# One store per tile of expert rows instead of four, in a two-block transformer kernel

## The chip, the cores and the metric

The kernel runs on one core of one Trainium2 chip. The metric is the device time of one execution in microseconds (us), lower being better. Three runs of the kernel before gave 2915.06, 2917.82 and 2921.65 us; the median is 2917.82 us. The engines named below are TensorE (PE, with its weight loads as PEld), VectorE (DVE), ScalarE (ACT), GpSimd (POOL) and SyncE (SP). SP, ACT and POOL also issue DMAs; in the profile their queues are SPq, ACTq and POOLq. The core has 16 DMA engines that carry out what all three issue.

## The reference

Two transformer blocks run one after the other on 256 tokens of 2048 features. The change touches only the end of the second block, a mixture of experts with 32 experts of width 256, of which each token takes two:

```python
def hierarchical_moe(h, w_group, b_group, w_route, b_route, w_gate, w_up, w_down):
    ...
    top_val, top_idx = lax.top_k(e_logits, TOP_K)
    weights = jax.nn.softmax(top_val, axis=-1) * p_group
    ...
    def expert_block(args):
        xb, e = args
        act = jax.nn.silu(xb @ w_gate[e]) * (xb @ w_up[e])
        return act @ w_down[e]

    ys = lax.map(expert_block, (xs, block_e)).reshape(capacity, d)
    picked = ys[slot].reshape(n, TOP_K, d)
    return jnp.einsum('nkd,nk->nd', picked, weights.astype(picked.dtype))
```

The block then returns `x + gate2 * m`, with `m` the result of this function.

## The kernel before

The first block, the feed-forward layer and the second block's mixer take the first 2250 us or so. They are not touched. The rest is routing and then the function `experts` (from line 2547), from about 2340 us to the end.

`experts` works on 48 tiles (`MOE_TILES`) of 32 rows (`ROWS`). A tile is up to 32 (token, expert) pairs of one expert. The weights of an expert are three units of 2 MB: two for the gate and up projections, one for the down projection. The tiles come in 16 rounds of three: the two regular tiles of two experts, and between them a spare tile for the rows of an expert that has more than 32. SP loads the units of the regular tiles (L2529); POOL loads the units of a spare tile (L2533) under a condition that is false when the spare tile is empty, so that an empty spare tile moves no bytes. The buffer `moe_raw` has two slots of three units. A new load into a slot waits until TensorE has used what stood there (`free`, `used_up`, `used_down`).

For each tile TensorE multiplies (`up`, L2605), folds the partial sums (L2616), and multiplies down (`down`, L2628) into a PSUM bank of 128 partitions x 512. Its 128 partitions are four strips of 32: strip q holds the tile's 32 rows, columns 512q to 512q + 511. VectorE multiplies the bank by the gate into one of eight staging buffers (`take`, L2732, `STAGED` = 8). ACT then stores the staged tile to the array `expert_rows` in DRAM, 1536 rows of 2048 columns (`store`, L2674 to L2679), with one DMA per strip, so four per tile and 192 in all. Each of them adds 16 to the semaphore `stored` of that staging buffer.

What waits for the stores: `take` of tile n waits for the stores of tile n - 8, which had the same staging buffer; and after the last tile POOL waits for all stores (L2753) and then gathers the rows of each token with four indirect DMAs (L2756). VectorE adds them to `x` with the routing weights (L2766), and SP writes the result.

ACT does its work in program order: for each tile `silu` of the tile before, `part` of this one, for some tiles a `spread`, and then the store of the tile two before. VectorE's order is `hidden`, `spread` or `places` for some tiles, and `take` of the tile before. `down` of tile n waits for `take` of tile n - 2.

Of the kernel before, what the change touches and what calls it, by code (L numbers as in the profile page):

```python
# [22 lines left out]
COLS = 512  # L23
# [18 lines left out]
ROWS = 32  # L42
MOE_TILES = EXPERTS + (2 * T - EXPERTS) // ROWS + 1
# [2504 lines left out]
def experts(nc, k, io, e, x, xn_hi, xn_lo, sorting, scale, shift, gate_rows):  # L2548
# [3 lines left out]
    def summed(tile):  # L2552
        return bank(k, tile % 2)

    def folds(tile):
        return bank(k, 2 + tile % 2)[:, 0:4 * ROWS].rearrange("p (a c n) -> p a c n", a=2, c=2)

    def outs(tile):
        return bank(k, 4 + tile % 2)

    def gathers(piece):
        return bank(k, 6 + piece % 2).rearrange("p (c n) -> p c n", c=4)

    def strip(n):
        return slice(ROWS * n, ROWS * n + ROWS)
    with nc.Block(no_gpsimd_drain=True) as block:
        @block.sync
        def _(sp):
            for n in range(3, MOE_TILES):
                if n % 3 != 1:  # L2570
                    for u in range(e.UNITS):
                        e.free(sp, n - 2 if n % 3 == 0 else n - 3, u)
                        e.load(sp, n, u)
# [76 lines left out]
        @block.scalar  # L2650
        def _(act):
            def spread(piece):
                act.wait_ge(e.gathered, piece + 1)
                quad, g = piece // 4, piece % 4
                if quad >= 2:
                    act.wait_ge(e.used_up, 8 * (quad - 1))
                for c in range(4):
                    n = 4 * g + c
                    act.activation(e.x_t[:, quad % 2, n, :], gathers(piece)[:, c, :], ACT.Identity, scale=scale(n),
                                   bias=shift(n)).then_inc(e.x_act, 1)  # L2660

            def silu(tile):
                act.wait_ge(e.folded, tile + 1)
                if tile >= 2:
                    act.wait_ge(e.hid_done, tile - 1)
                act.activation(e.silu[:, tile % 2], folds(tile)[:, 0], ACT.Silu).then_inc(e.silu_done, 1)

            def part(tile):
                act.wait_ge(e.used_up, 2 * tile + 2)
                if tile >= 2:  # L2670
                    act.wait_ge(e.folded, tile - 1)
                act.activation(e.part[:, tile % 2], summed(tile), ACT.Copy).then_inc(e.parts, 1)

            def store(tile):  # L2674
                act.wait_ge(e.y_done, tile + 1)
                at = ROWS * Sorting.ORDER[tile]
                for q in range(4):
                    act.dma_start(io["rows"][at:at + ROWS, q * COLS:(q + 1) * COLS], e.stage[strip(q), tile % e.STAGED])\  # L2678
                       .then_inc(e.stored[tile % e.STAGED], 16)  # L2679
            for g in (0, 2):  # L2680
                spread(g)
            for tile in range(MOE_TILES):
                if tile:
                    silu(tile - 1)
                part(tile)
                if tile % 2 == 0 and tile + 4 < MOE_TILES:
                    spread(tile + 4)
                if tile >= 2:
                    store(tile - 2)
            silu(MOE_TILES - 1)  # L2690
            store(MOE_TILES - 2)
            store(MOE_TILES - 1)

        @block.vector
        def _(dve):
            s.eng = dve

            def places(quad):
                if quad >= 2:
                    dve.wait_ge(e.gathered, 4 * (quad - 1))  # L2700
                own = sorting.of("slot")[:, quad * P:(quad + 1) * P]
                for t in range(TT):
                    s.step(dve.tensor_scalar(e.place[:, quad % 2, t, :], own, sorting.slot[:, t, 0:1], None, ALU.is_equal))
                s.settle()
                for t in range(TT):
                    rows = e.place[:, quad % 2, t, :]
                    ins = dve.scalar_tensor_tensor(rows, own, sorting.slot[:, t, 1:2], rows.bitcast(F32), ALU.is_equal, ALU.add)  # L2707
                    if t == 0:
                        s.step(ins)
                ins.then_inc(e.staged, 1)  # L2710

            def spread(piece):
                dve.wait_ge(e.gathered, piece + 1)
                quad, g = piece // 4, piece % 4
                if quad >= 2:
                    dve.wait_ge(e.used_up, 8 * (quad - 1))
                for c in range(4):
                    n = 4 * g + c
                    dve.tensor_scalar(e.x_t[:, quad % 2, n, :], gathers(piece)[:, c, :], scale(n), shift(n), ALU.mult, ALU.add)\
                       .then_inc(e.x_dve, 1)  # L2720

            def hidden(tile):
                dve.wait_ge(e.silu_done, tile + 1)
                if tile >= 2:
                    dve.wait_ge(e.used_down, tile - 1)
                dve.tensor_tensor(e.hid[:, tile % 2], e.silu[:, tile % 2], folds(tile)[:, 1], ALU.mult).then_inc(e.hid_done, 1)

            def take(tile):
                dve.wait_ge(e.used_down, tile + 1)
                if tile >= e.STAGED:  # L2730
                    dve.wait_ge(e.stored[tile % e.STAGED], 64 * (tile // e.STAGED))
                dve.tensor_tensor(e.stage[:, tile % e.STAGED], outs(tile), gate_rows[:], ALU.mult).then_inc(e.y_done, 1)  # L2732
            places(0)
            places(1)
            for g in (1, 3):
                spread(g)
            for tile in range(MOE_TILES):
                if tile:
                    hidden(tile - 1)
                if tile % 2 and tile + 4 < MOE_TILES:  # L2740
                    spread(tile + 4)
                if tile % 4 == 0 and tile // 4 + 2 < quads:
                    places(tile // 4 + 2)
                if tile:
                    take(tile - 1)
            hidden(MOE_TILES - 1)
            take(MOE_TILES - 1)
    rows = [[e.raw[:, 0, c, t * D:(t + 1) * D] for c in range(2)] for t in range(TT)]
    with nc.Block(no_gpsimd_drain=True) as block:
        @block.gpsimd  # L2750
        def _(pool):
            for n in range(e.STAGED):
                pool.wait_ge(e.stored[n], 64 * len(range(n, MOE_TILES, e.STAGED)))  # L2753
            for t in range(TT):
                for c in range(2):
                    pool.indirect_dma_start(rows[t][c], None, io["rows"],  # L2756
                                            bass.IndirectOffsetOnAxis(ap=sorting.row[:, t, c:c + 1], axis=0))\
                        .then_inc(e.row_in[2 * t + c], 16)

        @block.vector  # L2760
        def _(dve):
            s.eng = dve
            for t in range(TT):
                for c in range(2):
                    dve.wait_ge(e.row_in[2 * t + c], 16)
                    ins = dve.scalar_tensor_tensor(x[:, t, :], rows[t][c], sorting.weight[:, t, c:c + 1], x[:, t, :],  # L2766
                                                   ALU.mult, ALU.add)
                    if c == 0:
                        s.step(ins)
                        s.settle()  # L2770
                ins.then_inc(k.out_ready, 1)

        @block.sync
        def _(sp):
            for t in range(TT):
                sp.wait_ge(k.out_ready, t + 1)
                sp.dma_start(io["out"][t * P:(t + 1) * P, :], x[:, t, :]).then_inc(k.out_written, 16)
            sp.wait_ge(k.out_written, 16 * TT)
# [362 lines left out]
```

## Time and profile before

| | |
|---|---|
| time, median of 3 runs | 2917.82 us |
| the profiled execution | 2915.06 us, of which the span is 2913.4 us |
| mean granted TensorE clock | 0.897 |
| TensorE busy | 2432.8 us (84% of the span) |
| VectorE busy | 1146.2 us (39%) |
| ScalarE busy | 810.1 us (28%) |
| bytes moved by DMA | 610.14 MB in 61371 packets |
| issues of the changed store | 192 of 64 KB |

The span is the time from the first to the last instruction in the trace; the execution's own time is 1.66 us longer. The page gives each engine's busy time over the whole span, but the kernel is a row of stages with different limits, so for a change that touches one stage the numbers of that stage count. The page's second section cuts the span into 40 slices of 72.8 us and shows each engine's busy share in tenths. The third counts the DMA packets of each queue: q1 carries what SP issues, q10 what ACT issues, q0 what POOL issues, and its last column is the time of the packets as a share of the time of all 16 DMA engines.

### The profile page before, as it was taken

The numbers are of one execution on the slowest core, as the hardware profiler recorded it, in microseconds if no ns is written. First come the engines' busy times: TensorE is split into PE (matmuls) and PEld (weight loads), VectorE is DVE, ScalarE is ACT, GpSimd is POOL, SyncE is SP. The second block draws the span as 40 slices with busy tenths as digits, with TensorE's granted clock in tenths as the row PEclk, the third lists the DMA queues.
The fourth block names the chain that finished last, engine by engine and source line by source line (L and its number), as shares of the span: only waits on it lengthen the run. The fifth ranks groups of instructions, "written<-read, shape, count | busy, mean of one in ns | idle before, by whom it ended". The sixth has DMA issues, their size and how long they took to land. (4 is left out here: it accounts for less than half of the span.)

```text
span 2913.4 us, 42630 instructions
## 1 busy us (share of the span) xinstructions
PE 2432.8 (84%) x18072; PEld 1896.7 (65%) x18072; DVE 1146.2 (39%) x1421; ACT 810.1 (28%) x995; POOL 10.7 (0%) x56
## 2 busy tenths in 40 slices
PE   5998769977888978699999999987928466888895
PEld 5995559944876865499999989966723432344342
DVE  4753445543453410345555555554442211111112
ACT  3443223312212321244344344334310211111110
POOL 0000000000000000000000000000000000000000
PEclk8998889988886989899999999998969577899987
DMA  4447542476114432255555554524410479999998
GB/s 184 195 188 298 223 174 116 173 288 282 60 60 174 173 120 82 102 184 187 188 190 180 195 189 177 199 77 181 184 47 0 189 297 382 386 427 427 427 417 354
DMA packets 61371, 610.14 MB, mean 209 GB/s; under 512 B 8850, under 2 KB 9234, under 8 KB 16146
## 3 DMA queue, kind: packets, MB, share of 16 engines
q1 hardware_dynamic: 50114, 572.03, 49.3%
q0 software_dynamic: 1872, 23.07, 1.9%
q10 hardware_dynamic: 9216, 12.60, 1.2%
q8 instruction: 130, 2.13, 0.3%
q14 instruction: 39, 0.32, 0.0%
HBM read 674.76 MB, written 14.68 MB: 237 GB/s over the span
## 5 line engine op out<-in xcount | busy, mean ns | idle before, releaser
L1883 DVE TENSOR_TENSOR ffn_w_lo<-ffn_raw,ffn_w_hi 128x2048 fp32r<-128x2048 f32 x128 | 293.1, 2291 | 234.6 <-ACT ffn_w_hi L1876 234.6
L1876 ACT ACTIVATE ffn_w_hi<-ffn_raw 128x2048 fp32r<-128x2048 f32 x128 | 244.9, 1914 | 360.6 <-PE psum L1915 355.8
L1913 PE MATMUL psum<-u_hi,ffn_w_hi 128*128 128x256 f32 x1024 | 291.1, 284 | 15.1 <-DVE ffn_w_lo L1883 14.0
L2605 PE MATMUL psum<-moe_raw,moe_x_t 128*32 128x512 f32 x1536 | 217.3, 690 | 88.3 <-DMA moe_raw<-in_moe 86.5
L1914 PE MATMUL psum<-u_lo,ffn_w_hi 128*128 128x256 f32 x1024 | 290.8, 284 | 0.0
L1915 PE MATMUL psum<-u_hi,ffn_w_lo 128*128 128x256 f32 x1024 | 290.8, 284 | 0.0
L1913 PEld LDWEIGHTS psum<-u_hi,ffn_w_hi 128*128 128x128 f32 x1024 | 197.7, 193 | 16.0 <-DVE ffn_w_lo L1883 14.2
L1913 PE MATMUL psum<-ffn_w_hi,ffn_hid_hi 128*128 128x512 f32 x512 | 199.4, 389 | 0.0
L1914 PE MATMUL psum<-ffn_w_lo,ffn_hid_hi 128*128 128x512 f32 x512 | 199.4, 389 | 0.0
L1915 PE MATMUL psum<-ffn_w_hi,ffn_hid_lo 128*128 128x512 f32 x512 | 199.2, 389 | 0.0
L1914 PEld LDWEIGHTS psum<-u_lo,ffn_w_hi 128*128 128x128 f32 x1024 | 197.6, 193 | 0.5
L1915 PEld LDWEIGHTS psum<-u_hi,ffn_w_lo 128*128 128x128 f32 x1024 | 197.6, 193 | 0.0
L2605 PEld LDWEIGHTS psum<-moe_raw,moe_x_t 128*32 128x32 f32 x1536 | 49.3, 120 | 197.4 <-issue 168.5
L295 PE MATMUL psum<-dn_u_hi,dn_w_hi 128*128 128x256 f32 x512 | 146.0, 285 | 15.2 <-DVE dn_w_lo L284 15.2
L296 PE MATMUL psum<-dn_u_lo,dn_w_hi 128*128 128x256 f32 x512 | 145.7, 285 | 0.0
L297 PE MATMUL psum<-dn_u_hi,dn_w_lo 128*128 128x256 f32 x512 | 145.7, 285 | 0.0
L609 PE MATMUL psum<-ring,c_pad 128*32 128x512 f32 x768 | 115.6, 754 | 20.4 <-ACT mod_all L626 16.1
L295 PE MATMUL psum<-rw_u_hi,rw_w_hi 128*128 128x256 f32 x384 | 109.7, 286 | 11.6 <-DVE rw_w_lo L284 11.6
L2628 PE MATMUL psum<-moe_raw,moe_hid 128*32 128x512 f32 x768 | 98.5, 633 | 19.3 <-issue 13.8
L296 PE MATMUL psum<-rw_u_lo,rw_w_hi 128*128 128x256 f32 x384 | 109.5, 285 | 0.0
L297 PE MATMUL psum<-rw_u_hi,rw_w_lo 128*128 128x256 f32 x384 | 109.5, 285 | 0.0
L295 PEld LDWEIGHTS psum<-dn_u_hi,dn_w_hi 128*128 128x128 f32 x512 | 99.2, 194 | 15.3 <-DVE dn_w_lo L284 15.3
(539 smaller groups left out, 4373.5 us busy)
## 6 DMA issues: line engine op xcount, KB each, us to landing
ring<-in_stream SPq DMA_DIRECT2D x107, 2048.0 KB, 11.0
moe_raw<-in_moe SPq DMA_DIRECT2D x96, 2048.0 KB, 18.3
ffn_raw<-in_ffn SPq DMA_DIRECT2D x128, 1024.0 KB, 4.8
moe_raw<-in_moe POOLq DMA_DIRECT2D x48, 2048.0 KB
expert_rows<-moe_stage ACTq DMA_DIRECT2D x192, 64.0 KB, 8.2
x<-in_x SPq DMA_DIRECT2D x2, 1024.0 KB, 7.5
mem<-in_mem SPq DMA_DIRECT2D x2, 1024.0 KB, 14.7
out<-x SPq DMA_DIRECT2D x2, 1024.0 KB, 4.4
```

The lines of the kernel that those rows point to most:

```text
L295: pe.matmul(out, hi, self.u_hi[:, chunk, :], start=chunk == 0, stop=False)
L296: pe.matmul(out, hi, self.u_lo[:, chunk, :], start=False, stop=False)
L297: mm = pe.matmul(out, lo, self.u_hi[:, chunk, :], start=False, stop=chunk == KC - 1)
L609: mm = pe.matmul(self.k.psum[32 * q:32 * q + 32, b, :], self.c_pad[:, UNIT_KC * half + c, :], self.k.ring[:, slot, c, :], start=half == 0 ...
L1876: act.activation(self.w_hi[:, number % self.HIGHS], self.raw[:, number % self.RAWS], ACT.Copy)\
L1883: dve.tensor_tensor(self.w_lo[:, number % self.LOWS], self.raw[:, number % self.RAWS], self.w_hi[:, number % self.HIGHS].bitcast(F32), ALU ...
L1913: pe.matmul(out, lhs[0], rhs[0], start=start, stop=False)
L1914: pe.matmul(out, lhs[0], rhs[1], start=False, stop=False)
L1915: return pe.matmul(out, lhs[1], rhs[0], start=False, stop=stop)
L2605: mm = pe.matmul(summed(tile)[strip(q), :], e.x_t[:, tile // 4 % 2, UNIT_KC * u + c, strip(tile % 4)], w[:, c * COLS:(c + 1) * COLS], star ...
L2628: mm = pe.matmul(outs(tile)[strip(q), :], e.hid[:, tile % 2, c, :], w[:, c * D + q * COLS:c * D + (q + 1) * COLS], start=c == 0, stop=c == 1)
```

## The change

The four DMAs of `store` become one. The staged tile, all 128 partitions, is the source. The destination is the tile's 32 rows seen as a block of three dimensions with the strip first: 4 strips, then 32 rows, then 512 columns. A store now adds 16 to its semaphore in place of four times 16, so the three places that count change from 64 to 16 per tile. The bytes, the places that they go to, and everything else stay.

```diff
             def store(tile):
                 act.wait_ge(e.y_done, tile + 1)
                 at = ROWS * Sorting.ORDER[tile]
-                for q in range(4):
-                    act.dma_start(io["rows"][at:at + ROWS, q * COLS:(q + 1) * COLS], e.stage[strip(q), tile % e.STAGED])\
-                       .then_inc(e.stored[tile % e.STAGED], 16)
+                rows = io["rows"][at:at + ROWS, :].rearrange("r (q n) -> q r n", q=4)
+                act.dma_start(rows, e.stage[:, tile % e.STAGED]).then_inc(e.stored[tile % e.STAGED], 16)
...
                 if tile >= e.STAGED:
-                    dve.wait_ge(e.stored[tile % e.STAGED], 64 * (tile // e.STAGED))
+                    dve.wait_ge(e.stored[tile % e.STAGED], 16 * (tile // e.STAGED))
...
             for n in range(e.STAGED):
-                pool.wait_ge(e.stored[n], 64 * len(range(n, MOE_TILES, e.STAGED)))
+                pool.wait_ge(e.stored[n], 16 * len(range(n, MOE_TILES, e.STAGED)))
```

On ACT's queue, in the middle of `experts`, the program before has these rows for two tiles in a row (the last number of a row is the size of what it writes; the wait is named in brackets):

```order
L2666 ACTIVATE moe_silu<-psum 128x64 [waits moe_hid_done,moe_folded]
L2672 ACTIVATE moe_part<-psum 128x512 [waits moe_folded,moe_used_up]
L2678 DMA expert_rows<-moe_stage 32x512 [waits moe_y_done]
L2678 DMA expert_rows<-moe_stage 32x512 x3
L2666 ACTIVATE moe_silu<-psum 128x64 [waits moe_hid_done,moe_folded]
L2672 ACTIVATE moe_part<-psum 128x512 [waits moe_folded,moe_used_up]
```

and the changed program these:

```order
L2666 ACTIVATE moe_silu<-psum 128x64 [waits moe_hid_done,moe_folded]
L2672 ACTIVATE moe_part<-psum 128x512 [waits moe_folded,moe_used_up]
L2678 DMA expert_rows<-moe_stage 4x32x512 [waits moe_y_done]
L2666 ACTIVATE moe_silu<-psum 128x64 [waits moe_hid_done,moe_folded]
L2672 ACTIVATE moe_part<-psum 128x512 [waits moe_folded,moe_used_up]
```

Four rows of 32x512 became one of 4x32x512, at the same place with the same wait; nothing else moved. At the end of the stage, ACT's rows for the last two tiles were before:

```order
L2666 ACTIVATE moe_silu<-psum 128x64 [waits moe_hid_done,moe_folded]
L2678 DMA expert_rows<-moe_stage 32x512 [waits moe_y_done]
L2678 DMA expert_rows<-moe_stage 32x512 x3
L2678 DMA expert_rows<-moe_stage 32x512 [waits moe_y_done]
L2678 DMA expert_rows<-moe_stage 32x512 x3
```

and are now:

```order
L2666 ACTIVATE moe_silu<-psum 128x64 [waits moe_hid_done,moe_folded]
L2678 DMA expert_rows<-moe_stage 4x32x512 [waits moe_y_done] x2
```

Eight issues became two. The instructions of TensorE, VectorE, GpSimd and SP are the same and in the same order.

## Rows read from the trace of the kernel before

**Rows 1.** The page, section 2: DMA share in tenths, 40 slices of 72.8 us.
```profile
DMA  4447542476114432255555554524410479999998
```

**Rows 2.** Stretches of the experts' stage: busy time (count) by engine, clock, DMA share, GB/s.
```profile
2340.00:2368.00 28.00, 22.77 (x171) 10.77 (x163) 2.50 (x7) 5.03 (x10) 1.80 (x3) 0.87 0.83 329
2368.00:2500.00 132.00, 83.74 (x596) 37.26 (x598) 14.77 (x40) 14.08 (x36) 3.26 (x8) 0.78 0.87 358
2500.00:2880.00 380.00, 328.89 (x2572) 154.68 (x2564) 63.82 (x169) 53.62 (x136) 1.63 (x37) 0.91 1.01 426
2880.00:2893.00 13.00, 6.84 (x59) 2.48 (x58) 1.82 (x4) 1.04 (x3) 0.02 (x1) 1.00 0.55 194
```

**Rows 3.** The chain that ended last, 2525 to 2600 us: start, length, what.
```profile
2528.82 20.97 DMA moe_raw<-in_moe
...
2560.18 20.82 DMA moe_raw<-in_moe
...
2591.39 20.86 DMA moe_raw<-in_moe
```

**Rows 4.** DMA queues, 2500 to 2880 us: packets, MB, share of 16 engines; then issues.
```profile
q1 hardware_dynamic: 10435, 151.87, 93.9%
q10 hardware_dynamic: 6908, 9.45, 6.7%
...
expert_rows<-moe_stage ACTq DMA_DIRECT2D x145, 64.0 KB, 8.5
```

**Rows 5.** DMA over the whole span: queues, then issues: count, KB each, median to landing.
```profile
q1 hardware_dynamic: 50114, 572.03, 49.3%
...
q10 hardware_dynamic: 9216, 12.60, 1.2%
...
ring<-in_stream SPq DMA_DIRECT2D x107, 2048.0 KB, 11.0
moe_raw<-in_moe SPq DMA_DIRECT2D x96, 2048.0 KB, 18.3
ffn_raw<-in_ffn SPq DMA_DIRECT2D x128, 1024.0 KB, 4.8
...
expert_rows<-moe_stage ACTq DMA_DIRECT2D x192, 64.0 KB, 8.2
x<-in_x SPq DMA_DIRECT2D x2, 1024.0 KB, 7.5
mem<-in_mem SPq DMA_DIRECT2D x2, 1024.0 KB, 14.7
out<-x SPq DMA_DIRECT2D x2, 1024.0 KB, 4.4
rw_ar<-in_lora SPq DMA_DIRECT2D x1, 1536.0 KB
...
b_route<-in_b_route SPq DMA_DIRECT2D x1, 0.1 KB
```

**Rows 6.** DMA issues of the store, 2368 to 2500 us.
```profile
expert_rows<-moe_stage ACTq DMA_DIRECT2D x36, 64.0 KB, 8.0
```

**Rows 7.** Line 2678: duration min/median/max in ns; then its time to landing.
```profile
L2678 ACTq DMA_DIRECT2D expert_rows<-moe_stage x192: 308/442/1574, 2368.4 to 2890.4; - x192
...
DMA to landing us min/median/max: 1.6/8.2/17.0
```

**Rows 8.** Who waited for whom, 2250 to 2914 us: total, times, longest.
```profile
ACT moe_silu L2666 <- PE psum L2616: 330.6, 48, 16.7
```

**Rows 9.** The end of the stage, in order of time: start, length, instruction [idle before].
```profile
2880.95 1.92 PE L2605 MATMUL psum<-moe_raw,moe_x_t 128*32 128x512 f32 x16 [0.69 <-DMA moe_raw<-in_moe]
...
2885.88 4.96 ACTq L2678 DMA_DIRECT2D expert_rows<-moe_stage  x8
...
2888.38 0.69 DVE L2732 TENSOR_TENSOR moe_stage<-psum,gate_rows 128x512 f32<-128x512 f32 x1 [2.05 <-PE psum L2628]
2892.98 0.98 POOL L2756 DMA_INDIRECT moe_raw<-expert_rows,row_of  x1 [14.69 <-DMA expert_rows<-moe_stage]
```

## The prediction

> **What bounds the kernel now.** Only the last stage is touched, so I looked first for where it stands and what limits it. In the page's slices the DMA share goes to nine tenths from the 33rd slice and stays there until the last, which is the experts' stage [rows 1]. The stretches say it more closely: from 2368 to 2500 us the share is 0.87, from 2500 to 2880 us it is 1.01 at 426 GB/s, and from 2880 to 2893 us 0.55 [rows 2]. A share of 1.01 means that no DMA engine has a gap. The chain of waits confirms it: in each round of three tiles one entry of about 21 us waits for weights, and from one to the next are 31.4 and 31.2 us [rows 3]. TensorE's clock is no bound there (granted 0.91, waits for weights in every round).
>
> What fills a round of 31.3 us? SP's queue takes 93.9% and ACT's stores take 6.7% of 380 us [rows 4]: 356.8 and 25.5 us of every DMA engine. The 145 store issues of that stretch are 36.25 tiles, so one tile's stores cost each of the 16 engines 25.5 / 36.25 = 0.70 us. The stores are small, but they lie on the resource that sets the end, as long as it has no gap.
>
> **What the change does to the packets.** The important question is how many DMA engines one issue is spread over, and the trace lets a reader count it. A store before has 32 rows of 2 KB. 192 issues made 9216 packets [rows 5], which is 192 x (32 + 16): 32 data packets and 16 completions. For SP's queue: 107 + 96 + 128 + 2 + 2 + 2 issues, and 11 single ones of which the first stands in the rows, are 348 issues of 128 partitions. 348 x (128 + 16) = 50112. The 349th, `b_route`, has one row. The queue's total is 50114 [rows 5], so that issue had one data packet and one completion, not sixteen. So in this kernel an issue with 32 or 128 leading rows is completed by 16 engines and one with a leading 1 by a single engine: the spread follows the leading count of the shape. The new store's source leads with 128 partitions, but its destination was rearranged to lead with q, a count of 4. No issue of the kernel before leads with 4. Between its nearest rows (1 gives 1; 32 gives 16) I take that 4 gives 4: each of four engines gets one strip of 32 packets, and the other twelve get nothing. I also take that they are the same four each time, as 48 issues of one shape differ in nothing but their addresses.
>
> The Trainium skill has a rule for exactly this, in "DMA: Bandwidth & Descriptors", section "Why a DMA increments its semaphore by 16 and not by 1": the engines used are the largest number up to 16 that divides the slowest dimension of both sides, and for SP and ACT they are always the lowest-numbered ones. By that rule 4 and 128 give four, the same four each time. The counts of 50114 and 9216 packets agree with it at 1, 32 and 128; no row shows it at 4, nor which engines they are.
>
> **The cost, step by step.** Per tile and DMA engine, before: 8 data packets and 4 completions, 0.70 us. By bytes alone it would be less: SP's queue moves 151.87 MB / 16 = 9.49 MB per engine in 356.8 us, 26.6 GB/s; a tile's 262 KB over 16 engines is 16.4 KB, 0.62 us. The remaining 0.08 us I split by number of packets, 0.055 to the data. So the data is 0.67 us. After, on four engines: four times the data, 2.70 us, and one completion (0.01 us). Extra on each of the four: 2.71 - 0.70 = 2.0 us per tile (bounds 4 x 0.62 - 0.70 = 1.8 and 4 x 0.70 - 0.70 = 2.1). Weight loads are spread over all 16 and complete when the last engine is done, so they go at the pace of these four.
> - Steady stretch, 2500 to 2880 us: 36.25 tiles x 2.0 = +72.5 us. Nothing hides it: the share is 1.01. A round becomes 31.3 + 6.0 = 37.3 us.
> - 2368 to 2500 us: 36 issues are 9 tiles [rows 6], +18 us of work on four engines. The engines have gaps of 0.13 x 132 = 17.2 us there. Staged tiles wait in eight buffers, so a store may be late and run in a gap. I let the gaps take 17: +1 us.
> - The tail: about 3 tiles, +6 us of work, against 0.45 x 13 = 5.9 us of gaps from 2880 to 2893 us, while TensorE finishes the last tiles [rows 2, 9]: 0 us. Stores that are still queued when the last weights land use this same gap.
> - Issue time: 192 issues of 442 ns become 48 [rows 7]. ACT loses 64 us of issuing or so, but it sits 330.6 us waiting for TensorE's fold [rows 8]; hidden. At the end it counts: the last tile is staged at 2889.07 us and three fewer issues are behind it [rows 9], 3 x 0.44 = -1.3 us. If the new issue takes longer than one old one (the longest was 1574 ns), it gives back 1.1 us.
> - New waiting: a store of 32 packets per engine, in turn with weight packets, lands later than the present 8.2 us (longest 17.0 us). Per round the four engines must serve 96 store packets beside 48 weight packets (6 units x 128 / 16). If they took turns one by one, 48 would be left over each round, and eight staged tiles (256 packets) would be full after about five rounds. From then on `take` waits for a staging buffer; behind it on VectorE are the next `hidden`, `spread` and `places`, and `down` two tiles on waits for `take`, then SP for `down`. That wait is the 2 us per tile in another form, not to be added, as long as the four engines stay busy during it.
>
> Sum: 72.5 + 1 + 0 - 1.3 = +72 us. The profiled execution took 2915.06 us, 2.8 below the median of the runs, so I forecast 2915 + 72 = 2987 us, 2.5% over the profile. This case's own bounds: with 1.8 us per tile and all gaps used 0.9 x 73 = +63 (2978 us); with 2.1 us and no gap used 48 x 2.1 = +101 (3016 us).
>
> **The rivals.**
> - *All 16 engines still share the store* (the source's 128 partitions decide). Then the data is as before, and what goes is three of four completions per tile and the issue time at the end. For it: the source leads with 128, and all other issues with 128 were spread over 16. Against: the destination's 4. Price: completions at most 48 x 3 x 0.02 = 2.9 us of an engine's time, nearer 1 us since they are tiny, and -1.3 us at the end: 2912 us, between 2911 and 2915. This is the way that doesn't end slower. It holds wherever the split is taken from the source. The Trainium skill speaks on this side too, in "DMA: Bandwidth & Descriptors", section "Rules for kernel authors": join small transfers, as under 64 KB one pays mostly overhead. Here the issue is 64 KB and takes 442 ns on an engine that waits anyway, so by that rule too only these few microseconds would come.
> - *Four engines per issue, but other ones each time.* Then each tile's store is slower to land but the load evens out over a round. Buffers are eight deep, so nothing waits; only the last tile's 2.7 instead of 0.7 us shows: 2915 us. For it is nothing in the rows, against it nothing either.
> - *Four engines, and they also run dry.* When `take` is held up, TensorE frees the weight slots late, and the four engines could have drained their stores before new loads are issued. The stretch with such gaps has a share of 0.87 [rows 2]. With 13% gaps over the lengthened steady stretch, 0.13 x 452 = +59 us: 3046 us. Against it: eight staged tiles are a long queue (256 packets, 21 us at 2.70 / 32 us each) that bridges such gaps.
>
> **How the numbers follow.** The likeliest case, four fixed engines, has 0.72; the same with gaps 0.10; 16 engines 0.11; four changing ones 0.05; 0.02 for the rest. The time is that of the likeliest, 2987 us. The range takes its bounds of 2978 to 3016, widened downward for gaps that hide more (2962) and upward to half of the dry case (3032). The cases outside, near 2913, hold 0.16. Less than 0.2% (5.8 us) can't be told from no change here. Slower by more than that are the first two cases and part of the rest, 0.83; same 0.14; faster 0.03, since the best that the 16-engine case gives is 4 us.
>
> **What would show it.** In the changed profile, q10 would have 48 x (128 + 4) = 6336 packets if four engines complete a store, against 48 x (128 + 16) = 6912 for sixteen. The mean DMA share from 2500 us on would fall, to about 31.3 / 37.3 = 0.84, though the four are full; the rounds in the chain would be 37 us apart instead of 31.3; the store's median time to landing would rise from 8.2 to over 20 us; `moe_stage` on VectorE would begin to wait for stores. Everything up to 2340 us should be as before. The prediction is wrong if the packets count 6912, and its size is wrong if they count 6336 and a round takes 31 or over 40 us.

## The result, and the profile after

The changed kernel takes 2994.75 us (median of 4 runs, 2988.88 to 3001.13) against 2919.74 us for the kernel before in the same comparison (4 runs, 2915.06 to 2924.55). The ratio is 1.0257 with a 95% interval of 1.0229 to 1.0286: slower by 75 us. The forecast was 2987 us. The profiled execution took 2992.39 us (span 2990.7), 77.3 us more than that of before.

The page of the changed kernel, sections 2 and 3 (DMA share in tenths, then GB/s, in 40 slices of 74.8 us; then queues: packets, MB, share of 16 engines):

```profile
DMA  4447443565214510455555555334204599888986
GB/s 187 197 169 312 195 170 138 199 274 225 114 54 168 202 73 40 169 184 183 197 183 183 197 183 183 141 135 174 108 0 184 202 386 382 362 354 333 416 343 260
...
q1 hardware_dynamic: 50114, 572.03, 48.2%
...
q10 hardware_dynamic: 6336, 12.58, 1.1%
```

ACT's queue has 6336 packets where it had 9216 [rows 5]. 6336 = 48 x (128 + 4): four completions per store. The weights' queue has its 50114 packets as before. In the last slices the share is mostly 8 where it was 9 [rows 1]. The same amount of work is there, but it is no longer spread evenly.

To see where the 77 us went I take the start of three `take` operations, of the 1st, the 10th and the 46th tile. From the timelines (start, length, instruction), first the kernel before:

```profile
2361.89 0.69 DVE L2732 TENSOR_TENSOR moe_stage<-psum,gate_rows 128x512 f32<-128x512 f32 x1 [0.52 <-PE psum L2628]
...
2500.36 0.69 DVE L2732 TENSOR_TENSOR moe_stage<-psum,gate_rows 128x512 f32<-128x512 f32 x1 [5.20 <-PE psum L2628]
...
2877.61 0.69 DVE L2732 TENSOR_TENSOR moe_stage<-psum,gate_rows 128x512 f32<-128x512 f32 x1 [3.12 <-PE psum L2628]
```

and the changed kernel, with its last tile and the first gather:

```profile
2366.12 0.69 DVE L2731 TENSOR_TENSOR moe_stage<-psum,gate_rows 128x512 f32<-128x512 f32 x1 [0.52 <-PE psum L2628]
...
2505.17 0.69 DVE L2731 TENSOR_TENSOR moe_stage<-psum,gate_rows 128x512 f32<-128x512 f32 x1 [5.19 <-PE psum L2628]
...
2940.87 0.69 DVE L2731 TENSOR_TENSOR moe_stage<-psum,gate_rows 128x512 f32<-128x512 f32 x1 [3.12 <-PE psum L2628]
...
2957.87 0.69 DVE L2731 TENSOR_TENSOR moe_stage<-psum,gate_rows 128x512 f32<-128x512 f32 x1 [2.05 <-PE psum L2628]
2970.31 0.98 POOL L2755 DMA_INDIRECT moe_raw<-expert_rows,row_of  x1 [28.75 <-DMA expert_rows<-moe_stage]
```

| stretch | before | after | difference |
|---|---|---|---|
| start to 1st tile staged (no store yet) | 2361.9 | 2366.1 | +4.2 |
| 1st to 10th tile | 138.5 | 139.1 | +0.6 |
| 10th to 46th tile, 12 rounds | 377.3 (31.4 a round) | 435.7 (36.3 a round) | +58.5 |
| 46th tile to the end of the span | 35.8 | 49.8 | +14.1 |

The first line is in code that the change doesn't touch; the profiled executions of the runs below place that point anywhere from 2361.9 to 2376.9 us, so 4 us there can't be told from nothing. The other three lines hold +73 us.

TensorE's clock is not where they come from. Its granted share fell from 0.91 [rows 2] to between 0.83 and 0.86 in the four stretches of 100 us from 2500 to 2900 us, and TensorE's busy time per round rose from 27.1 to 28.5 us; but its idle time per round rose more, from 4.2 to 7.8 us, so it waits longer and doesn't set the round.

That only four engines are at work can be read directly from the end of the stage. From 2959 to 2970 us nothing but the last stores moves (changed kernel, DMA queues of that stretch; share in tenths and GB/s in slices of 0.275 us):

```profile
DMA  2222222222222222222222222222222222110000
GB/s 97 104 104 104 97 104 104 97 104 104 104 97 112 97 97 104 104 104 97 112 97 97 104 104 104 97 112 97 97 104 104 104 82 82 60 45 15 0 0 0
...
q10 hardware_dynamic: 493, 0.98, 22.8%
```

While stores are queued the digit stays at 2, which stands for 0.2 to 0.3 (0.26 from 2959 to 2967 us; four of 16 engines are 0.25), and the rate is 97 to 112 GB/s, about a quarter of the 426 GB/s of all 16 [rows 2]. The 493 packets are nearly four stores that piled up. In the steady stretch the same picture shows in between (changed kernel, 2500 to 2940 us, slices of 11 us):

```profile
DMA  9999999469988877999992599999999299869939
GB/s 426 427 427 430 429 388 420 197 260 425 429 332 376 314 317 294 430 430 408 394 398 106 185 429 429 430 426 427 402 383 416 118 386 427 369 257 431 430 165 404
...
q1 hardware_dynamic: 10360, 150.80, 81.9%
q10 hardware_dynamic: 4555, 9.05, 5.3%
```

Full slices alternate with slices at 106 and 118 GB/s, the rate of four engines alone: in these, twelve engines have nothing to do, because no weight slot is free. SP, which loads the weights, waits longer for `down` to free one. These are its waits, from 2500 to 2880 us in the kernel before and then from 2500 to 2940 us in the changed one (total us, times, longest):

```profile
SPq L2529 <- PE psum L2628: 303.6, 24, 16.5
```

```profile
SPq L2529 <- PE psum L2628: 360.2, 24, 30.2
```

Why `down` is late, the other waits of the stage tell (changed kernel; total us, times, longest), and the durations of the store's issue (min/median/max ns):

```profile
DVE moe_hid L2725 <- ACT moe_silu L2666: 301.2, 48, 21.8
...
ACT moe_silu L2666 <- issue: 201.7, 15, 25.4
DVE moe_stage L2731 <- PE psum L2628: 160.6, 48, 13.1
```

```profile
L2678 ACTq DMA_DIRECT2D expert_rows<-moe_stage x48: 516/714/25912, 2372.6 to 2958.6; - x48
```

Before, ACT's `silu` waited for TensorE's fold all 48 times [rows 8]. Now ACT stands in its own store issue, which lasted up to 25.9 us; all 23 issues over 1 us add up to 241.5 us. The issue didn't wait for its tile to be staged, which had happened before each of the 48 began. `silu` is queued behind it, VectorE's `hidden` waits for `silu`, TensorE's `down` for `hidden`, and SP for `down`. VectorE's `take` waited for TensorE all 48 times and never for a staging buffer.

### The profile page after: what moved, and what is told of

It is laid out like the page before. It is cut to its first block and busy times, and to the rows that moved or that the text cites. A ratio compares the mean times of both kernels' runs of the same rounds, so it can differ in the third digit from the quotient of the medians.

```text
span 2990.7 us, 42486 instructions
## 1 busy us (share of the span) xinstructions
PE 2450.4 (82%) x18072; PEld 1901.9 (64%) x18072; DVE 1145.9 (38%) x1421; ACT 808.8 (27%) x995; POOL 10.7 (0%) x56
## 3 DMA queue, kind: packets, MB, share of 16 engines
q1 hardware_dynamic: 50114, 572.03, 48.2%
q0 software_dynamic: 1872, 23.07, 1.9%
q10 hardware_dynamic: 6336, 12.58, 1.1%
## 5 line engine op out<-in xcount | busy, mean ns | idle before, releaser
L2628 PE MATMUL psum<-moe_raw,moe_hid 128*32 128x512 f32 x768 | 112.0, 709 | 87.1 <-DVE moe_hid L2725 67.4
L2666 ACT ACTIVATE moe_silu<-psum 128x64 f32<-128x64 f32 x48 | 10.8, 224 | 427.9 <-PE psum L2616 226.2
L2725 DVE TENSOR_TENSOR moe_hid<-moe_silu,psum 128x64 f32<-128x64 f32 x48 | 10.6, 221 | 301.2 <-ACT moe_silu L2666 301.2
L2596 PEld LDWEIGHTS psum<-moe_place,xn_hi 128*128 128x128 f32 x384 | 79.6, 207 | 47.7 <-issue 40.2
```

Of the source, the lines that this page charges most:

```text
L2596: pe.matmul(gathers(piece)[:, c, :], xn_hi[:, t, own], rows, start=t == 0, stop=False)
L2628: mm = pe.matmul(outs(tile)[strip(q), :], e.hid[:, tile % 2, c, :], w[:, c * D + q * COLS:c * D + (q + 1) * COLS], start=c == 0, stop=c == 1)
```

## The experiments

Theory A: the leading count of an issue's shape sets how many engines share it, on ACT's queue they are the same ones each time, and the busiest engine's work (weights and stores) sets the round. Its rivals: B, a big issue of three dimensions is slow in itself; C, the cost is ACT's long issue and not the engines' load; and engines that change from issue to issue. For one to three the destination was made to lead with another count while bytes, piece size and number of issues stay; the pieces of a tile then land permuted within its own rows, so the gathered rows are mixed up and the output is not the reference's. The gathers move the same bytes from the same addresses. With `a=4` this form would be the changed kernel's own destination:

```diff
-                rows = io["rows"][at:at + ROWS, :].rearrange("r (q n) -> q r n", q=4)
+                rows = io["rows"][at:at + ROWS, :].rearrange("r m -> (r m)").rearrange("(s a n) -> a s n", a=16, n=COLS)
```

**One: lead 16.** Expected:

> One store per tile as in the changed kernel, of the same 256 KB in 128 pieces of 2 KB and also of three dimensions, but the destination leads with 16 (16 x 8 x 512); each tile's pieces land permuted within the tile's own 32 rows. Theory A (the leading count sets how many DMA engines share a store, and the load of the busiest engine sets the time): 16 engines, data 0.67 us per tile and engine as before, 48 x (128 + 16) = 6912 packets on ACT's queue, 0 to -4 us against before, so ratio 0.998 to 1.001. Theory B (one big issue of three dimensions is itself slow, or holds ACT up, whatever it leads with): as the changed kernel, ratio 1.026.

Ratio 0.9985 (0.9971 to 1.0000), 2916.47 against 2921.26 us. The queue, the issue's durations, and the 10th and 46th tile:

```profile
q10 hardware_dynamic: 6912, 12.59, 1.2%
...
L2678 ACTq DMA_DIRECT2D expert_rows<-moe_stage x48: 525/525/607, 2380.6 to 2901.2; - x48
...
2512.49 0.69 DVE L2731 TENSOR_TENSOR moe_stage<-psum,gate_rows 128x512 f32<-128x512 f32 x1 [5.19 <-PE psum L2628]
...
2887.39 0.69 DVE L2731 TENSOR_TENSOR moe_stage<-psum,gate_rows 128x512 f32<-128x512 f32 x1 [3.12 <-PE psum L2628]
```

Sixteen completions per store, no issue over 0.61 us, and a round of (2887.39 - 2512.49) / 12 = 31.2 us. One issue per tile is thus worth 0 to 8 us when it spreads over 16 engines, and B falls: size, dimensions and number of issues are those of the changed kernel.

**Two: lead 8** (`a=8`). Expected:

> The same with the destination leading with 8 (8 x 16 x 512). Theory A: 8 engines, 48 x (128 + 8) = 6528 packets; 1.35 us per tile on each instead of 0.70, so +0.65 us for 36.25 tiles of the steady stretch = +24 us; the early gaps hide 9 x 0.65 = 6 us, the tail gives back 1 us: +23 us, ratio 1.008, a round of three tiles 33.3 us instead of 31.3. Theory C (what costs is that ACT's issue is held up when more store packets are queued than weight packets can pass): 48 store packets stand beside 48 weight packets per round on each of 8 engines, so nothing piles up, no issue is held, ratio 1.000 to 1.002.

Ratio 1.0085 (1.0061 to 1.0110), 2945.80 us.

```profile
q10 hardware_dynamic: 6528, 12.58, 1.1%
...
L2678 ACTq DMA_DIRECT2D expert_rows<-moe_stage x48: 582/587/1162, 2379.2 to 2923.3; - x48
...
2511.01 0.69 DVE L2731 TENSOR_TENSOR moe_stage<-psum,gate_rows 128x512 f32<-128x512 f32 x1 [5.19 <-PE psum L2628]
...
2908.90 0.69 DVE L2731 TENSOR_TENSOR moe_stage<-psum,gate_rows 128x512 f32<-128x512 f32 x1 [3.12 <-PE psum L2628]
```

Eight completions, a round of 33.2 us. No issue was held (longest 1.16 us), and yet the time rose by 25 us. That is against C: the load costs without any hold.

**Three: lead 2** (`a=2`). Expected:

> The same with the destination leading with 2 (2 x 64 x 512). Theory A: 2 engines, 48 x (128 + 2) = 6240 packets; 5.4 us per tile on each instead of 0.70, +4.7 us per tile: 170 us in the steady stretch, 42 - 17 = 25 us before it, about 8 us at the end: +203 us, ratio 1.07, a round 45 us. If the engines of a store changed from issue to issue, the load would even out and the ratio stay near 1.00 to 1.01. Theory B: as the changed kernel, 1.026.

Ratio 1.0625 (1.0595 to 1.0655), 3104.57 us, 183 us more than before.

```profile
q10 hardware_dynamic: 6240, 12.58, 1.0%
...
2514.19 0.69 DVE L2731 TENSOR_TENSOR moe_stage<-psum,gate_rows 128x512 f32<-128x512 f32 x1 [3.76 <-PE psum L2628]
...
3054.63 0.69 DVE L2731 TENSOR_TENSOR moe_stage<-psum,gate_rows 128x512 f32<-128x512 f32 x1 [3.76 <-PE psum L2628]
```

Two completions, a round of 45.0 us as expected. The expected total of +203 us was 20 too high, most of it before the 10th tile: +6 us from the first `take` (2369.70 us) to the 10th, where 25 were expected. At the end only stores move again, at 51 GB/s on average from 3068 to 3082 us, with this share of the 16 engines (two of them are 12.5%):

```profile
q10 hardware_dynamic: 354, 0.71, 13.1%
```

Engines that changed from issue to issue would have evened the load out; on this queue they don't change.

**Four: four small issues that lead with 4.** The kernel before, with each 32 x 512 destination written as 4 x 8 rows:

```diff
-                    act.dma_start(io["rows"][at:at + ROWS, q * COLS:(q + 1) * COLS], e.stage[strip(q), tile % e.STAGED])\
-                       .then_inc(e.stored[tile % e.STAGED], 16)
+                    rows = io["rows"][at:at + ROWS, q * COLS:(q + 1) * COLS].rearrange("(s a) n -> a s n", a=4)
+                    act.dma_start(rows, e.stage[strip(q), tile % e.STAGED]).then_inc(e.stored[tile % e.STAGED], 16)
```

> The kernel before with its four stores of 64 KB per tile, but each destination of 32 rows written as 4 x 8 rows, so that it leads with 4. Same places, same bytes, same 192 issues. Theory A: four engines again, 192 x (32 + 4) = 6912 packets, the same four in every issue, 2.70 us of data and 4 completions per tile on each: +74 us, ratio 1.025 to 1.03, as the changed kernel. Theory B (one big issue): none of it is there, ratio 1.00. It also tells whether the engines are chosen by shape alone: if they changed between the four issues of a tile, 1.00.

The text on record says that the places are the same; they are not quite, since with this order of rows the 32 rows of a strip land permuted among themselves. Ratio 1.0265 (1.0235 to 1.0295), 2997.97 us.

```profile
q10 hardware_dynamic: 6912, 12.59, 1.1%
...
2503.33 0.69 DVE L2732 TENSOR_TENSOR moe_stage<-psum,gate_rows 128x512 f32<-128x512 f32 x1 [5.19 <-PE psum L2628]
...
2949.96 0.69 DVE L2732 TENSOR_TENSOR moe_stage<-psum,gate_rows 128x512 f32<-128x512 f32 x1 [3.12 <-PE psum L2628]
```

Here 6912 is 192 x (32 + 4). Four times as many issues, a quarter of the size each, and the same loss as the changed kernel within the intervals: with this leading count it makes no difference whether the issues are merged. ACT was held here too: 48 of the 192 issues lasted over 1 us, 223 us in all.

**Five and six: the store issued by GpSimd.** The changed kernel's store, and the one of experiment one, moved from ACT's program to GpSimd's:

```diff
         @block.gpsimd
         def _(pool):
+            def store(tile):
+                pool.wait_ge(e.y_done, tile + 1)
+                ...
+                pool.dma_start(rows, e.stage[:, tile % e.STAGED]).then_inc(e.stored[tile % e.STAGED], 16)
             for i in range(MOE_SPARE):
                 ...
                 for u in range(e.UNITS):
                     e.free(pool, 3 * i, u)
                     e.load_spare(pool, 3 * i + 1, u, at, filled)
+                    if u == 1 and i:
+                        store(3 * i - 1)
+                store(3 * i)
+                store(3 * i + 1)
+            store(MOE_TILES - 1)
```

> The changed kernel's store (4 x 32 x 512, one per tile) issued by GpSimd on its own queue instead of by ScalarE; GpSimd stores a tile as soon as it is staged, between its conditional loads. Theory A with fixed engines on every queue: the same four engines carry all stores, +72 us, ratio 1.025. Theory D (on this queue the four engines move on from issue to issue): per round of three tiles each engine gets 24 packets on average, as before the change, so about 0, ratio 0.998 to 1.005, plus what GpSimd's issuing costs, which e6_pool16 shows by itself. Where the issue held ScalarE up, that goes too, in both theories.

> As e5_pool4, with the destination leading with 16 (pieces permuted within the tile's rows): the control for GpSimd as issuer. Both theories: 16 engines, store load as before, ratio 0.998 to 1.003; if issuing from GpSimd costs by itself, this shows it, and e5_pool4 is read against it.

The output of the run that leads with 16 is mixed up as in experiment one. Leading with 4 the ratio is 1.0060 (1.0036 to 1.0084), 2936.35 us; leading with 16 it is 1.0001 (0.9989 to 1.0014), 2919.48 us. Of the run that leads with 4: queue, issues with time to landing (2500 to 2880 us), and the two tiles:

```profile
q0 software_dynamic: 9680, 9.38, 7.1%
...
expert_rows<-moe_stage POOLq DMA_DIRECT2D x36, 256.0 KB, 18.0
...
2513.63 0.69 DVE L2732 TENSOR_TENSOR moe_stage<-psum,gate_rows 128x512 f32<-128x512 f32 x1 [5.19 <-PE psum L2638]
...
2894.39 0.69 DVE L2732 TENSOR_TENSOR moe_stage<-psum,gate_rows 128x512 f32<-128x512 f32 x1 [3.12 <-PE psum L2638]
```

and of the one that leads with 16:

```profile
q0 software_dynamic: 2960, 9.70, 6.3%
...
expert_rows<-moe_stage POOLq DMA_DIRECT2D x37, 256.0 KB, 8.1
```

The very shape that costs 75 us from ACT costs 17 us from GpSimd. Its round is 31.7 us, so the load is nearly even over the engines, while each store takes 18.0 us to land instead of 8.1, so it is not spread like the one that leads with 16. Both fit four engines that move on from issue to issue, which is inferred from them and not seen. The Trainium skill says this of GpSimd's queue, in "DMA: Bandwidth & Descriptors", section "Why a DMA increments its semaphore by 16 and not by 1": the few engines are consecutive ones from a cursor that goes round. Even load and late landing agree; which engines they were, no record here names. The remaining 17 us were not taken apart by a run. The profiled executions place 14 us of them from the first `take` (2371.25 us) to the end of the span (2936.9 us): +3.9 us up to the 10th tile, +3.5 us in the twelve rounds and +6.7 us after the 46th. In the steady stretch GpSimd's queue has many more packets (9680 against 2960) and 7.1 instead of 6.3% of 380 us, 3 us.

**Seven: store no empty spare tile.** If stores lie on the bound, fewer of them must gain. The stores of spare tiles go to GpSimd, under the condition of their weight loads; the spare rows are filled once before:

```diff
                     e.load_spare(pool, 3 * i + 1, u, at, filled)
+                tile = 3 * i + 1
+                pool.wait_ge(e.y_done, tile + 1)
+                row = ROWS * Sorting.ORDER[tile]
+                for q in range(4):
+                    pool.dma_start(io["rows"][row:row + ROWS, q * COLS:(q + 1) * COLS], e.stage[strip(q), tile % e.STAGED],
+                                   cond=filled).then_inc(e.kept(tile), 16)
```

> The kernel before with its four stores of 32 x 512 per tile, but the stores of the 16 spare tiles are issued by GpSimd under the condition that already guards their weight loads, so that an empty spare tile stores nothing; the 512 rows of spare tiles are filled once with other data while the DMA engines stand idle during routing (2295 to 2340 us), and are never gathered. 13 of 16 spare tiles are empty by the 23.07 MB on GpSimd's queue (4.19 MB of gathers leave 9 weight units, three tiles). If the stores of the kernel before lie on the resource that bounds the steady stretch at 0.70 us per tile and engine, a round goes from 31.3 to 30.6 us and 13 x 0.70 = 9 us go: 2909 us against 2918, ratio 0.997. If small stores are hidden in the DMA's work, nothing goes: ratio 1.000.

Ratio 0.9992 (0.9976 to 1.0009), 2915.66 against 2919.14 us: not distinguishable from the kernel before, and its interval just excludes the 0.997 that was expected. The profiled execution does show a shorter round:

```profile
q10 hardware_dynamic: 6144, 8.40, 0.8%
...
2504.06 0.69 DVE L2749 TENSOR_TENSOR moe_stage<-psum,gate_rows 128x512 f32<-128x512 f32 x1 [5.19 <-PE psum L2646]
...
2874.07 0.69 DVE L2749 TENSOR_TENSOR moe_stage<-psum,gate_rows 128x512 f32<-128x512 f32 x1 [3.12 <-PE psum L2646]
```

A round is 30.8 us instead of 31.4, 7.2 us in twelve; the expectation had 30.6. It rests on one profiled execution of each kernel. In single runs that is smaller than the spread (before: 2912.61 to 2930.20 us over 21 runs). Whether a gain of a few microseconds is there stays open; no version beat the kernel before beyond doubt.

All rounds together, against theory A's value. A round's weights are 48 packets per engine, 31.3 us less the stores' 2.0; a tile's store data is 16 x 0.67 = 10.8 us, divided by the number of engines k:

| kernel | k | 29.3 + 3 x 10.8 / k | round measured | ratio |
|---|---|---|---|---|
| before (4 issues, lead 32) | 16 | 31.3 | 31.4 | 1 |
| one, lead 16 | 16 | 31.3 | 31.2 | 0.9985 |
| two, lead 8 | 8 | 33.4 | 33.2 | 1.0085 |
| changed kernel, lead 4 | 4 | 37.4 | 36.3 | 1.0257 |
| four, small, lead 4 | 4 | 37.4 | 37.2 | 1.0265 |
| three, lead 2 | 2 | 45.5 | 45.0 | 1.0625 |

One number per shape gives the rounds of five kernels to within 1.1 us; 29.3 comes from the first of the six lines. The largest difference is the changed kernel's own. Part of it is work put off. Of the tiles staged by the 10th `take` 83 store packets per engine had not started, by the 46th 137; at 84 ns each these 54 are 4.6 of the 13 us by which twelve rounds fall short of 12 x 37.4. In experiment four they grew only from 83 to 92, and its round is nearer. The rest of the 13 us is not taken apart.

## Why the prediction came out, and where its steps missed

- *Which resource bounds* (DMA share 1.01, rounds of 31.3 us): held. Round times follow the load of the busiest engines over a factor of eight in k.
- *The spread follows the leading count, 4 gives 4*: held, 6336 packets as forecast. It was an extrapolation between 1 and 32; experiments one to three fill in 2, 8 and 16, and four shows it at another size. The rule of the Trainium skill that the forecast weighed ("DMA: Bandwidth & Descriptors", on why a DMA increments its semaphore by 16) gives the same numbers, and the completions agree with it at 2, 4, 8 and 16.
- *The same four each time*: held. Lead 2 has the 45 us round that fixed engines give.
- *+2.0 us per tile*: held as a size. The times of queue q10's packets, added up, are 0.73 us per tile on each of 16 engines before and 2.72 us on each of four after; forecast were 0.70 and 2.71. From the first staged tile on, 73.1 us were measured and 72 forecast. That the sum is this near owes something to two terms that missed in opposite directions:
- *The split by stretches* missed. Steady stretch: forecast +72.5 us and a round of 37.3 us, measured +58.5 us and 36.3 us. Tail: forecast -1.3 us, measured +14.1 us. The step that failed is the tail's: I let its gaps take 6 us of store work and forgot that all stores still queued when the last weights land come due there. The last `take` came 17.0 us after the 46th, where it was 10.8 us, and the first gather began 12.4 us after the last `take` did, where it was 4.6 us [rows 9]. The work not done in the rounds was paid at the end; the sum stayed right because the four engines' work is the same either way. In experiment four less was put off: its round is 37.2 us and its tail shorter.
- *Before 2500 us*, +1 us forecast, +0.6 measured. The gaps didn't take all of the 18 us: at the 10th `take` 83 store packets per engine were waiting, 7.0 us of work, where 16 were waiting before, 1.3 us. So some 6 us were only put off.
- *New waiting* missed its place. I had eight staging buffers fill up and `take` wait. The wait came earlier, at ACT's issue itself, and thus on `silu` and `hidden`; `take` never waited for a buffer. That ACT's issues are hidden behind its waiting was right for issues of 442 ns and wrong for one of 25.9 us. I argue, and have not isolated, that this hold costs nothing of its own: the rounds are not longer than the load gives.
- *The DMA share*: 0.84 forecast. From 2500 to 2940 us the two queues had 81.9 and 5.3%, 0.87, as the round was shorter than forecast. *Landing over 20 us*: the changed profile gives no time to landing for this issue, so it can't be compared.
- *The rivals*: 16 engines is refuted by the completions, changing engines by the round (it is what GpSimd's queue seems to do). *Four engines that also run dry* would have been 3046 us: not seen in the time.
- *Slips that changed nothing*: in rows 1 the 33rd slice has seven tenths, nine begin with the 34th, and the last has eight. The lower bound's 0.9 x 73 is 66 and not 63 us, so 2981 and not 2978 us.

## What to carry to other kernels

Before joining several DMAs into one, look at what leads the new shape. Only the destination's count was varied here, while the source led with 128 or 32: from ACT's queue an issue whose destination leads with 4 was served by four of 16 engines, and the same ones each time. Count the completions in the page's packet total; on the queues of SP and ACT packets = issues x (pieces + engines) gave the spread at once. It doesn't for GpSimd's: there a store had 80 packets leading with 16 and 272 leading with 4 (q0's totals of 5712 and 14928, less the 1872 of the kernel before, over 48). Where DMA is the bound, multiply the piece time by the pieces per engine of the busiest engine, and remember that work put off by buffers falls due at the end of the stage.

## What the runs showed that was not expected

- A DMA issue can hold its engine. What decides when is open. In the changed kernel 280 data packets of the store queue had not started when the issue at 2533.6 us began, and it took 0.6 us; at 2543.9 us there were 344, and it took 9.8 us. But the number of packets alone doesn't decide: the issue at 2694.9 us passed in 0.5 us with 376 waiting, and the smaller issues of experiment four were held with about 240 to 320 waiting, most of them for 4.8 us each.
- The same shape from GpSimd's queue cost 0.6% instead of 2.6%.
- Merging four issues into one gained at most a few microseconds even when spread over 16 engines (0.9985, 0.9971 to 1.0000).
- The first staged tile came between 2361.9 and 2376.9 us in the profiled executions of nine kernels that are the same up to routing or nearly so, 15 us; a difference of a few microseconds is better read from the rounds than from the total.
